# Start order of a token-mixing front and the place of two VectorE products in its chunk recurrence

**Profile.** How to read it: one execution, slowest core, us unless ns; L and a number is a source line. 1 busy time by engine, 2 the same in 40 slices (tenths; PEclk the granted TensorE clock), 3 DMA queues, 4 the chain that set the end, 5 groups by cost and what they waited for, 6 DMA issues and landing times.

```text
span 1660.7 us, 30080 instructions
## 1 busy us (share of the span) xinstructions
PE 1567.3 (94%) x10204; PEld 1346.4 (81%) x10204; DVE 760.7 (46%) x1536; ACT 653.9 (39%) x1054; POOL 660.1 (40%) x825
## 2 busy tenths in 40 slices
PE   5999999999788999879999999999999999999991
PEld 4789989989544757669999998999999999999980
DVE  4323788787768674423333333333333333333333
ACT  6434544434433312014444444444444444444443
POOL 3022236063203231415454544554555545445441
PEclk9999999999899999989999999999999999999995
DMA  5189321221350011459999999999999999999977
GB/s 179 51 269 312 128 77 54 72 76 52 118 213 26 27 64 39 170 180 317 322 326 317 327 321 330 324 325 321 318 329 324 323 326 323 326 323 329 318 226 234
DMA packets 100729, 375.17 MB, mean 226 GB/s; under 512 B 14944, under 2 KB 31905, under 8 KB 79695
## 3 DMA queue, kind: packets, MB, share of 16 engines
q1 hardware_dynamic: 60606, 246.60, 40.7%
q0 software_dynamic: 40080, 128.04, 28.6%
HBM read 300.68 MB, written 73.91 MB: 226 GB/s over the span
## 4 chain that ended last, share of the span: by engine, by line
PE 54%; DVE 1%; DMA 1%; ACT 0%; issue 0%; POOLq 0%; ACTq 0%; DVEq 0%; SPq 0%
PE gu L1732 34%; PE ype L1754 4%; PE yrest L1743 4%; PE ype L1755 4%; PE ype L1756 4%; PE xp L1713 3%; PE xp L1720 1%; DVE A L1917 1%; DMA acc_rows<-YE,sia 0%; DMA A<-acc_rows 0%; DVE WL L1880 0%; ACT WH L1804 0%; DVE rtf L1915 0%; ACT YE L1827 0%; ACT XS L1812 0%
## 5 line engine op out<-in xcount | busy, mean ns | idle before, releaser
L1732 PE MATMUL gu<-XS,place 128*128 128x160 f32 x4160 | 587.7, 300 | 0.7 <-ACT XS L1812 0.7
L1732 PEld LDWEIGHTS gu<-XS,place 128*128 128x128 f32 x4160 | 575.2, 190 | 6.2 <-ACT XS L1812 1.1
L1880 DVE TENSOR_TENSOR WL<-place,WH 128x2048 fp32r<-128x2048 f32 x65 | 149.4, 2298 | 320.2 <-ACT WH L1804 320.2
L1817 ACT ACTIVATE SS<-gu 128x160 f32<-128x160 f32 x130 | 39.5, 304 | 366.5 <-PE gu L1732 366.5
L1885 DVE TENSOR_TENSOR SS<-SS,gu 128x160 f32<-128x160 f32 x130 | 41.3, 318 | 259.8 <-ACT SS L1817 259.8
L1120 POOL DMA_INDIRECT slot_table<-pay,si x64 | 63.3, 988 | 185.6 <-DVEq L1418 168.6
L1827 ACT ACTIVATE YE<-ype,gta 128x512 f32<-128x512 f32 x130 | 89.5, 689 | 111.2 <-PE ype L1756 111.2
L1637 POOL COPY gta<-tables 128x1 f32 (+1 forms) x65 | 128.8, 1982 | 9.2 <-POOLq L960 9.2
L1651 POOL DMA_INDIRECT acc_rows<-YF,sib x65 | 104.3, 1604 | 64.5 <-POOL sib L1646 58.5
L1804 ACT ACTIVATE WH<-place 128x2048 fp32r<-128x2048 f32 x65 | 123.5, 1900 | 0.7 <-issue 0.7
L1655 POOL DMA_INDIRECT acc_rows<-YE,sia x65 | 103.1, 1586 | 27.7 <-issue 23.2
(11 more groups left out here) (311 smaller groups left out, 2856.9 us busy)
## 6 DMA issues: line engine op xcount, KB each, us to landing
place<-in_w_gate_e SPq DMA_DIRECT2D x65, 1024.0 KB
place<-in_w_up_e SPq DMA_DIRECT2D x65, 1024.0 KB
place<-in_w_down_e SPq DMA_DIRECT2D x65, 1024.0 KB
place<-in_w_in POOLq DMA_DIRECT2D x16, 512.0 KB, 7.1
late_parts<-wq_parts POOLq DMA_DIRECT2D x8, 1024.0 KB, 6.3
late_parts<-xn_parts POOLq DMA_DIRECT2D x8, 1024.0 KB, 5.9
wf_parts<-late_parts POOLq DMA_DIRECT2D x8, 1024.0 KB, 5.1
w_low<-late_parts POOLq DMA_DIRECT2D x8, 1024.0 KB, 5.1
```

The lines of the kernel that those rows point to most:

```text
L1732: last = pe.matmul(gu[f][:, k, :], raw[:, t, f * P:f * P + P], XS[:, q, t, :], start=(t == 0), stop=(t == KT - 1))
L1880: tt(WL[q][:, :], WR[q][2][:, :], WH[q][:, :].bitcast(F32), ALU.subtract).then_inc(s_dlo, 1)
```

**Old kernel.**

| what | value |
|---|---|
| median of 3 runs | 1661.65 us (1661.29 to 1662.3) |
| the profiled execution, its span | 1662.3 us, 1660.7 us |
| TensorE busy | 1567.3 us, 94% of the span |
| VectorE, ScalarE, GpSimd busy | 760.7, 653.9, 660.1 us |
| stretch 0 to 30 us | TensorE busy 12.99 us |
| stretch 30 to 172 us | TensorE busy 142.00 us |
| stretch 172 to 445 us (the turns) | TensorE busy 264.92 us, VectorE 221.33 us |

**Reference program.**

```python
h = jnp.concatenate([meta, x], axis=1)              # 16 meta tokens, 1024 tokens
proj = rmsnorm(h, norm_mix_g[l]) @ w_in[l]          # q, f_pre, i_val, g_out, b_gate, c_gate, v
def step(state, inp):                               # one chunk of 128 tokens
    qb, kb, vb, lfb = inp
    b = jnp.cumsum(lfb, axis=2)
    diff = b[:, :, :, None, :] - b[:, :, None, :, :]
    decay = jnp.exp(jnp.where(causal[:, :, None], diff, -jnp.inf))
    scores = jnp.einsum('bhtd,bhsd,bhtsd->bhts', qb, kb, decay)
    o = (jnp.einsum('bhts,bhsv->bhtv', scores, vb)
         + jnp.einsum('bhtd,bhdv->bhtv', qb * jnp.exp(b), state))
    b_last = b[:, :, -1:, :]
    state = (jnp.exp(b_last[:, :, 0, :])[..., None] * state
             + jnp.einsum('bhsd,bhsv->bhdv', kb * jnp.exp(b_last - b), vb))
    return state, o
```

**Modification.** Four things. The meta tile becomes the first of the nine instead of the last, and its load and that of the gain go ahead of the first row tile; the second row tile is loaded ahead of the 2 MB of `wi`. The four pairs of the split of `wi` are done in one block while the third tile is handled (`WI_AT = 2`), where they were interleaved with the first two, and the square root's early dummy is gone. TensorE transposes three tiles instead of two before the first values. In each turn VectorE computes `blast`, `QE` and `KE` right after the first score copy, where `KE` stood at l = 2 and `blast` and `QE` at l = 6.

```diff
@@ -127,7 +127,7 @@
         XN = sb("xn", [P, 2, D])
         xn = [XN[:, i, :].rearrange("p (t n) -> p t n", t=KT) for i in range(2)]
         ss = sb("ss", [P, TT + 1])
-        rstd = sb("rstd", [P, TT + 2])
+        rstd = sb("rstd", [P, TT + 1])
         gmix = sb("gmix", [P, KT])
 
         wi = K.wi
@@ -196,13 +196,14 @@
         s_kq = sem("kq_ready")
         s_o, s_oev, s_st, s_stk = sem("o_ready"), sem("o_stored"), sem("state_term"), sem("state_kept")
         block = ctx.enter_context(nc.Block())
-        order = list(range(TT + 1))
+        order = [TT] + list(range(TT))
         L1, L2 = HEADS, TT
         V_GROUPS = TT + 1
         NI = KT // 2
         FQ = V_GROUPS + 5 * L1
         LATE = 4 * HEADS
         CONV = 22
+        WI_AT = 2
         CUTS = (0, META + 3 * P, META + 6 * P, ALL)
         BLOCKS = [slice(a, b) for a, b in zip(CUTS, CUTS[1:])]
         AHEAD = (2 * KT, 3 * KT // 2)
@@ -229,11 +230,12 @@
                     sp.wait_ge(s_x[j - 4], 16)
                 sp.dma_start(xt[:, j, :], x[:, j, :]).then_inc(s_x[j % 4], 16)
 
+            sp.dma_start(xt[0:META, TT, :], ins["meta_tokens"]).then_inc(s_m, 16)
+            sp.dma_start(gmix[:, :], ins["norm_mix_g"].rearrange("l (p t) -> p (l t)", t=KT)).then_inc(s_m, 16)
             load_x(0)
-            sp.dma_start(gmix[:, :], ins["norm_mix_g"].rearrange("l (p t) -> p (l t)", t=KT)).then_inc(s_m, 16)
-            sp.dma_start(xt[0:META, TT, :], ins["meta_tokens"]).then_inc(s_m, 16)
+            load_x(1)
             sp.dma_start(K.wi[:, :, :], w_in[:, :, COL_I:COL_I + HW]).then_inc(s_wi, 16)
-            for j in range(1, TT):
+            for j in range(2, TT):
                 load_x(j)
             for s, col in ((0, COL_F), (1, COL_Q)):
                 sp.dma_start(wbuf[s], w_in[:, :, col:col + P]).then_inc(s_w[s], 16)
@@ -360,7 +362,7 @@
                 last.then_inc(s_tr, 1)
 
             def values(j):
-                pe.wait_ge(s_lo, j + 1)
+                pe.wait_ge(s_lo, TT + 1 if j == TT else j + 2)
                 if j >= 2:
                     pe.wait_ge(s_out, j - 1)
                 for t in range(KT):
@@ -381,12 +383,12 @@
                 last.then_inc(s_mm, 1)
 
             pe.wait_ge(s_c, 3)
-            for c in range(2):
+            for c in range(3):
                 turned(c)
             for j in range(TT):
                 values(j)
-                if j + 2 <= TT:
-                    turned(j + 2)
+                if j + 3 <= TT:
+                    turned(j + 3)
             values(TT)
 
             with pe.Fori(0, L1) as i:
@@ -550,44 +552,30 @@
                     act.sem_inc(s_t, 1)
                 act.activation(duo[k % 2][:, 0, :], raws[k % 2], ACT.Copy).then_inc(s_ph, 1)
 
-            def scaled(c):
-
+            act.wait_ge(s_c, 3)
+            root(0)
+            for c in range(TT + 1):
+                if c < TT:
+                    root(c + 1)
                 j, n = order[c], rows_of(c)
                 act.wait_ge(s_rs, c + 1)
                 if c >= 2:
                     act.wait_ge(s_tr, c - 1)
                 act.activation(xs[c % 2][0:n, :], xt[0:n, j, :], ACT.Copy, scale=rstd[0:n, j:j + 1]).then_inc(s_xs, 1)
-
-            def values_high(k):
-
-                pair = slice(2 * k, 2 * k + 2)
-                act.activation(WI[0][:, pair, :], wi[:, pair, :], ACT.Copy).then_inc(s_wsh, 1)
-
-            act.wait_ge(s_c, 3)
-            act.activation(rstd[:, TT + 1:TT + 2], K.eps[:, 0:1], ACT.Sqrt)
-            root(0)
-            scaled(0)
-            act.wait_ge(s_wi, 16)
-            values_high(0)
-            high(0)
-            root(1)
-            values_high(1)
-            scaled(1)
-            for k in range(2, NI):
-                values_high(k)
-            root(2)
-            for c in range(2, TT + 1):
-                if c < TT:
-                    root(c + 1)
-                scaled(c)
-                high(c - 1)
-                if c >= 3:
-                    keep_values(c - 3)
+                if c >= 1:
+                    high(c - 1)
+                if c == WI_AT:
+                    act.wait_ge(s_wi, 16)
+                    for k in range(NI):
+                        pair = slice(2 * k, 2 * k + 2)
+                        act.activation(WI[0][:, pair, :], wi[:, pair, :], ACT.Copy).then_inc(s_wsh, 1)
+                if c >= 4:
+                    keep_values(c - 4)
             high(TT)
-            keep_values(TT - 2)
+            keep_values(TT - 3)
             split(0, 0)
             split(1, 0)
-            for j in range(TT - 1, TT + 1):
+            for j in range(TT - 2, TT + 1):
                 keep_values(j)
 
             act.wait_ge(s_lbx, 1)
@@ -757,8 +745,13 @@
                 dve.sem_inc(s_t, 1)
                 tt(duo[k % 2][:, 1, :], raws[k % 2], duo[k % 2][:, 0, :].bitcast(F32), ALU.subtract).then_inc(s_pl, 1)
 
-            def keep_turned(c):
-
+            recip(0)
+            dve.wait_ge(s_m, 32)
+            for c in range(TT + 1):
+                if c < TT:
+                    recip(c + 1)
+                if c >= 1:
+                    low(c - 1)
                 n = rows_of(c)
                 dve.wait_ge(s_tr, c + 1)
                 if c >= 2:
@@ -767,29 +760,11 @@
                     last = tt(xn[c % 2][:, 4 * half:4 * half + 4, 0:n], pt[2 * (c % 2) + half][:, :, 0:n],
                               bcast(gmix[:, 4 * half:4 * half + 4], n), ALU.mult)
                 last.then_inc(s_ev, 1)
-
-            def values_low(k):
-
-                pair = slice(2 * k, 2 * k + 2)
-                dve.wait_ge(s_wsh, k + 1)
-                tt(WI[1][:, pair, :], wi[:, pair, :], WI[0][:, pair, :].bitcast(F32), ALU.subtract).then_inc(s_wsl, 1)
-
-            recip(0)
-            dve.wait_ge(s_m, 32)
-            keep_turned(0)
-            values_low(0)
-            low(0)
-            recip(1)
-            values_low(1)
-            for k in range(2, NI):
-                values_low(k)
-            keep_turned(1)
-            recip(2)
-            for c in range(2, TT + 1):
-                if c < TT:
-                    recip(c + 1)
-                low(c - 1)
-                keep_turned(c)
+                if c == WI_AT:
+                    for k in range(NI):
+                        pair = slice(2 * k, 2 * k + 2)
+                        dve.wait_ge(s_wsh, k + 1)
+                        tt(WI[1][:, pair, :], wi[:, pair, :], WI[0][:, pair, :].bitcast(F32), ALU.subtract).then_inc(s_wsl, 1)
             low(TT)
             split_low(0, 0, NI + 1)
             split_low(1, 0, NI + 2)
@@ -912,19 +887,17 @@
                 step(tt(SCT[:, :, :], sc[0][:, :].rearrange("p (h t) -> p h t", h=HEADS),
                         K.ident[:, :].rearrange("p (o t) -> p o t", o=1).to_broadcast([P, HEADS, P]), ALU.mult))
                 dve.sem_inc(s_p, 1)
+                dve.wait_ge(s_ee, i + 2)
+                step(nc.vector.tensor_copy(blast[:, :].rearrange("p (h o) -> p h o", o=1), QE[:, :, P - 1:P]))
+                tt(QE[:, :, :], QE[:, :, :], QS[:, :, :], ALU.mult)
+                step(tt(KE[:, :, :], KK[:, :, :], DK[:, :, :], ALU.mult))
+                dve.sem_inc(s_ke, 1)
                 for l in range(1, NL):
                     factors(l)
                     if l + 2 < NL:
                         logs(l + 2)
                     keep_scores(l - 1)
 
-                    if l == 2:
-                        dve.wait_ge(s_ee, i + 2)
-                        step(tt(KE[:, :, :], KK[:, :, :], DK[:, :, :], ALU.mult))
-                        dve.sem_inc(s_ke, 1)
-                    if l == NL - 1:
-                        step(nc.vector.tensor_copy(blast[:, :].rearrange("p (h o) -> p h o", o=1), QE[:, :, P - 1:P]))
-                        tt(QE[:, :, :], QE[:, :, :], QS[:, :, :], ALU.mult)
                     if ahead and l == 1:
                         clamp(P, FP[:, bass.ds(i + 1, 1), :, :].rearrange("p o h t -> p (o h) t"))
                     if ahead and l >= 3:
```

**Predicted.** TensorE was taken to bound both the start and the turns, so a stall or late start there passes on to the end. Terms +1 (start) and +4.5 us (three turns) gave about 1667 us, 8 times in 10 between 1661 and 1673 us.

**Outcome.** New time over old: 1.0056, so slower.

The kernel after takes 1669.78 us (median of 4 runs, 1667.85 to 1672.77) against 1661.47 us before (4 runs), 8.3 us longer. The ratio on record is 1.0056, with a 95% interval of 1.0041 to 1.0072; the medians of the larger sets of runs, 15 after (1670.29 us, 1666.3 to 1675.51) and 25 before (1660.98 us, 1658.93 to 1665.23), give the same, the two medians above 1.0050. The profiled executions differ by 7.6 us.

The account below looks back on a forecast made before the run.

Parts of the forecast that it names:

- the three turns: Turns like that at 282 us: nearly the whole 1.75 us of moved work adds to level 3's 0.95 us stall; 3 x 1.5 = +4.5 us.
- the last turn: End of the turns: it gains at its end about what it loses early, so nothing was added to the sum.
- The start: Before the first values product: weights wait behind one more tile, first values at about 21.5 us; +1 us, give or take 2.
- strongest way to the other side: VectorE's slow stretch falls on moved products, level 3 stall unchanged, start 1 us earlier: about 1660.5 us; over 0.2% faster 0.08.

**Why the prediction had the direction and most of the size, and where its steps missed.**

The main cause of the outcome: moving two products (`KE`, `QE`) and a small copy ahead of `factors(1)`, the operands for which TensorE waits at score level 2, used up the slack of that level. It also put `KE`, and in turns 1, 3 and 5 (counted from 0) the first half of `factors(1)` too, beside the last two products of GpSimd's convolution (`y` times `B`), which slowed them. So TensorE, which bounds the turns, stalled 2.0 to 2.2 us there in each of the four odd turns. Two runs show it: with the start order put back and only the turns changed the kernel took 1671.2 us (ratio 1.0048 to the kernel before), and with the whole change in place but GpSimd's two products held back by a later wait it took 1661.65 us (ratio 1.0001). With only the start order changed the ratio was 1.001.

**The total.** Forecast were 1667 us, +5.5 us; measured were 1669.78 us, +8.3 us by the medians. The sum held one term that was right, one whose mechanism was incomplete, one that was wrong, and lacked one. That it came so near is in part luck: the three turns were put 1.3 us too high (4.5 us against 3 times 1.08 us), and 3.1 us in the last turn and behind a fallen clock were not in it.

**The start: right in size, with two misses that cancel.** Said was that the third row tile, landing behind the weights of the values, would put the first values at about 21.5 us and cost 1 us, give or take 2. They began at 21.59 us, though that tile came at 14.39 us and not at 13 us: the work from there to the first values was 1.3 us shorter than estimated. In the profiled execution the first projection behind the values was not late at all (78.57 us against 78.74 us), but single executions scatter: over three traces each it began at 77.22, 78.74 and 79.00 us with the old start order and at 78.57, 79.63 and 79.72 us with the new one, 1.0 us later in the mean. With only the start order changed the kernel took 1.001 times the time before (interval 1.0001 to 1.002), that is +0.2 to +3.3 us.

**Turns 1, 3 and 5: right place, wrong account.** Said was that about 1.75 us of moved work would come nearly whole on top of the 0.95 us that TensorE already stalled at level 3, 1.5 us net a turn. The size of the moved work was right: from the start of the first score copy to the end of `factors(1)` VectorE took 1.68 us before and 3.31 us with the change in place and GpSimd held back, 1.63 us more. But level 2 had 1.36 us of slack (`factors(1)` ended at 289.04 us, level 2 began at 290.40 us), so that the moved work alone costs 1.63 less 1.36, 0.27 us, against 0.21 us of stall measured there. What the account left out was that GpSimd's products would now lie before level 2 and not behind it. They lengthened `KE` by 1.17 us (1.86 against 0.69) and the first half of `factors(1)` by 0.75 us (1.18 against 0.43). In the kernel after the same stretch came to 5.23 us, 3.55 us more than before, and 3.55 less 1.36 gives 2.19 us, against 2.15 us measured. At level 3 nothing was left to add, since the old stall of 0.95 us, which GpSimd had made there, was gone; in the kernel before it went too when GpSimd's products were held back. So the stall moved from level 3 to level 2 and grew by 1.2 us; turns 3 and 5 are 1.08 us longer each, less than the 1.5 us said.

The prediction had named this overlap, VectorE's slow stretch beside GpSimd's convolution falling on the moved products, but as its strongest way to the other side, to about 1660.5 us. It fell on them, but it hurt and did not help, because they now stand ahead of the level that TensorE waits for.

**The last turn: wrong.** Said was that it would gain at its end what it lost early. TensorE stalled 2.02 us at its level 2, where it had stalled 0.26 us (first the kernel before, then the kernel after), and the turn became 1.48 us longer:

```profile
424.86 1.10 PE L445 MATMUL sc<-wi 128*128 128x64 f32 x8 [0.26 <-DVE wi L890]
```

```profile
431.35 0.88 PE L447 MATMUL sc<-wi 128*128 128x64 f32 x6 [2.02 <-DVE wi L865]
428.62 1.76 DVE L893 TENSOR_TENSOR place<-place 128x512 f32<-128x512 f32 x1
```

Here only `KE` was lengthened, to 1.76 us; `factors(1)` ran at 0.42 us a half. TensorE still had projection work between the levels up to the fifth, so that the early stall pushed that work back, and little was given back at its end. With GpSimd's products held back that turn took 25.88 us, close to the 25.75 us before.

**The clock: missing.** No term stood for it. After one of the four stalls of 2.0 to 2.2 us in the profiled execution the granted clock was 0.58 in the next 4 us, with 512-column matmuls at 0.63 us in place of 0.39 to 0.40 us, and that turn took 1.6 us more than its like. In the run with only the turns changed it happened after two of four, at 1.6 and 3.1 us. Where the stalls were shorter it did not happen in the turns of the traces here: the kernel before, the start alone changed, and both kernels with GpSimd held back, where the longest stall between two levels is 0.97 us. The 1.2 to 1.6 us that TensorE waits at the first score product of turn 0, in all six traces, were not followed by a fall either.

**The sum as it came out**, from the two traces: start -0.2, turns 3 and 5 1.08 us each, turn 1 1.08 us and 1.6 us of clock, the last turn 1.48 us, even turns +0.1 us: 6.2 us at the end of the turns. The other 1.4 us lie in stages whose code is the same (+0.3 and +1.1 us), and what makes them is not settled; single executions of the kernel after differ by several us (1666.3 to 1675.51).

VectorE's slowing beside GpSimd is what the Trainium skill states in "SBUF — State Buffer", section "SBUF: two separate sides": VectorE and GpSimd share one pair of ports, taken as an exclusive lock for a whole instruction, and a VectorE instruction with two SBUF inputs contends for it against a GpSimd operation that reads SBUF. The traces agree: products of two SBUF tiles were lengthened by 1.92 us in sum beside 2.98 us of GpSimd products, with `KE` ending 0.55 us after the first of these (291.52 to 292.82 us) and the first half of `factors(1)` 0.28 us after the second (292.90 to 294.50 us), and a score copy that reads PSUM took 0.44 us while GpSimd ran its products, as it does alone.

**What to carry to other kernels.**

Where TensorE waits for VectorE at fixed points, an instruction moved ahead of such a point costs its undisturbed time and also what another engine adds to it in its new place, so read what GpSimd does in that very stretch before you add up durations. If a GpSimd operation has slack, a later wait on it can undo the loss: one line gave back about 8 us here (1661.65 us against 1669.78 us). Price a stall of TensorE by its length and, from about 2 us on in these traces, with some chance (three of eight here) of a stretch at half clock behind it.

**What was not expected of the hardware.**

A pause of 2.15 to 2.17 us was enough for the granted clock to fall from its upper level to its lower one in three of the eight turns that had a pause of 2.0 to 2.2 us (the kernel after, and the one with only the turns changed), at 1.6, 1.6 and 3.1 us; the other five, of 2.02 to 2.16 us, kept it. A pause of 2.86 or 2.87 us behind the turns was followed by a granted clock of 0.57 to 0.67 over the next 4 us in four of six traces, and by the full clock in that time in the other two. Two products of GpSimd of 512 columns each held up VectorE's instructions with two SBUF inputs by 1.9 us where they ran beside `KE` and `factors(1)`, and by 2.6 us where they ran beside the logs of the kernel before (1.96 and 1.50 us in place of 0.42 us each).
